# Extra identity matmuls of TensorE in steps of the RWKV inverse

**Trace summary.** How to read it: one execution, slowest core, us unless ns; L and a number is a source line. 1 busy time by engine, 2 the same in 40 slices (tenths; PEclk the granted TensorE clock), 3 DMA queues, 4 the chain that set the end, 5 groups by cost and what they waited for, 6 DMA issues and landing times.

```text
span 2217.0 us, 76758 instructions; the slowest of 8 cores (2177.8 to 2217.0 us)
## 1 busy us (share of the span) xinstructions
PE 1646.1 (74%) x33028; PEld 1074.0 (48%) x33028; DVE 1337.5 (60%) x2030; ACT 1381.9 (62%) x2407; POOL 613.9 (28%) x1009
## 2 busy tenths in 40 slices
PE   0577688787787787787787777766626863979998
PEld 0345555555555555555556665555413431434553
DVE  1565865856766767757757676677523432773754
ACT  2677776877777777777777776656326422553632
POOL 0331331331322322322323222122012384501221
PEclk9787887787797788787798888877658885989999
DMA  5101101001001001001000000000090387902011
GB/s 166 48 22 40 39 5 41 27 16 41 22 22 41 22 22 41 22 22 41 10 34 22 22 22 7 24 5 7 10 292 1 74 123 137 182 10 95 10 58 38
DMA packets 55022, 104.47 MB, mean 47 GB/s; under 512 B 6608, under 2 KB 32720, under 8 KB 54672
## 3 DMA queue, kind: packets, MB, share of 16 engines
q1 hardware_dynamic: 24144, 79.47, 10.4%
q0 software_dynamic: 30528, 19.90, 6.7%
HBM read 107.44 MB, written 11.80 MB: 54 GB/s over the span
## 4 chain that ended last, share of the span: by engine, by line
PE 39%; ACT 21%; DVE 20%; issue 11%; POOL 5%; DMA 3%; SPq 1%; ACTq 0%; POOLq 0%; DVEq 0%
PE pall L568 14%; PE pall L604 9%; PE pall L1818 4%; POOL wu L1297 2%; ACT NL L904 2%; ACT xsq L828 2%; PE pall L626 2%; DVE t L1010 2%; POOL actT L2000 2%; PE pall L579 2%; PE pall L1328 2%; DVE TT L1035 2%; DVE clb L992 1%; DVE At L1008 1%; ACT hd L1871 1%
## 5 line engine op out<-in xcount | busy, mean ns | idle before, releaser
L568 PE MATMUL pall<-uT,w_in_bf 128*128 128x512 bf16 (+2 forms) x1568 | 330.2, 369 | 5.3 <-DVE S L1071 3.5
L904 ACT ACTIVATE NL<-pall 128x1024 bf16<-128x1024 f32 x260 | 251.5, 1019 | 26.4 <-PE pall L604 25.9
L604 PE MATMUL pall<-NL 64*64 64x64 bf16 (+1 forms) x9360 | 215.3, 203 | 59.1 <-ACT NL L904 24.0
L604 PEld LDWEIGHTS pall<-NL 64*64 64x64 bf16 x9360 | 195.5, 120 | 122.3 <-issue 121.2
L568 PEld LDWEIGHTS pall<-uT,w_in_bf 128*128 128x128 bf16 x1568 | 157.4, 105 | 153.4 <-issue 56.7
L1035 DVE TENSOR_TENSOR TT<-pall,TT 128x496 bf16<-128x496 f32 (+4 forms) x325 | 177.7, 580 | 77.4 <-PE pall L604 75.8
L848 ACT ACTIVATE tmp<-pall,pc 128x512 f32<-128x512 f32 (+2 forms) x196 | 118.2, 609 | 156.2 <-PE pall L568 155.2
L1145 POOL COPY carry<-tmp 128x1 f32<-128x1 f32 x196 | 36.3, 185 | 623.3 <-ACT tmp L848 622.9
L1806 PE MATMUL pall<-u2T,wu 128*128 128x384 bf16 (+1 forms) x1056 | 199.7, 351 | 1.7 <-ACT u2T L1859 1.7
L1176 POOL TENSOR_TENSOR TT<-NL,eye 128x512 bf16<-128x512 bf16 x65 | 74.9, 1153 | 302.2 <-DVE NL L1024 302.2
L1806 PEld LDWEIGHTS pall<-u2T,wu 128*128 128x128 bf16 x1056 | 104.0, 99 | 95.0 <-issue 12.0
(11 more groups left out here) (239 smaller groups left out, 3928.5 us busy)
## 6 DMA issues: line engine op xcount, KB each, us to landing
xb<-xl SPq DMA_DIRECT2D x65, 512.0 KB, 4.1
wu<-w_up POOLq DMA_DIRECT2D x176, 64.0 KB, 3.5
hb<-hmid SPq DMA_DIRECT2D x20, 512.0 KB, 3.5
xbc<-xl SPq DMA_DIRECT2D x11, 512.0 KB, 17.6
w_dn_bf<-w_down POOLq DMA_DIRECT2D x22, 256.0 KB, 16.5
hmid<-xrc SPq DMA_DIRECT2D x10, 512.0 KB, 4.3
out<-hb SPq DMA_DIRECT2D x10, 512.0 KB, 2.6
kbuf<-w_in SPq DMA_DIRECT2D x4, 896.0 KB, 5.8
```

What stands on the lines that cost most here:

```text
L568: ins = e.matmul(b[:, 0:W], w_in[:, dk, cc * 128:(cc + 1) * 128], uT[:, dk, 0:W], start=(dk == 0), stop=(dk == 7))
L604: ins = e.matmul(b[sub64(s), to], left[(sub64(s),) + lcol(h)], right[(sub64(s),) + at], start=True, stop=True)
L904: ins = e.activation(out=NL[x][n][:, :, :, :].rearrange("p f z c -> p z f c"), in_=ringR["LN", ch, lev].rearrange("p z (f c) -> p z f c", ...
```

**Timings so far.**

| | us |
|---|---|
| median of 3 (2211.48 to 2221.83) | 2216.05 |
| the profiled execution, its own time | 2218.59 |
| its span, on core 3 | 2217.0 |
| TensorE busy there | 1646.1 (74%) |
| TensorE weight loads | 1074.0 (48%) |
| VectorE busy | 1337.5 (60%) |
| ScalarE busy | 1381.9 (62%) |
| GpSimd busy | 613.9 (28%) |
| chain that ended last | PE 39%, ACT 21%, DVE 20%, issue 11% |

**Reference program.**

```python
def rwkv7_step(S, inp):
    r, w, k, v, a, b = inp
    sa = jnp.einsum('bhij,bhj->bhi', S, a)
    S = S * w[:, :, None, :] + sa[..., None] * b[:, :, None, :] + v[..., None] * k[:, :, None, :]
    y = jnp.einsum('bhij,bhj->bhi', S, r)
    return S, y
...
    xs = tuple(jnp.moveaxis(t, 1, 0) for t in (r_h, w_h, k_h, v_h, -kk, kk * a_h))
    S0 = jnp.zeros((B, H, N, N), jnp.float32)
    _, y = lax.scan(rwkv7_step, S0, xs)
```

**Patch.** In some steps of the inverse, once the next PSUM bank is taken and before the wait for the operands, TensorE runs 2 to 6 matmuls of the identity on 512 columns of the projection weights into that bank; the products then overwrite it. This is done for the first chunk of a pair only (x == 0). In the T step the bank is taken before the operand waits instead of after them, as in the others. Nothing else changes: the same products, in the same order.

```diff
--- before.py
+++ after.py
@@ -405,6 +405,9 @@
 
         NPIECE = 20
         PAIR_STEPS = 11
+        FILL_FIRST = {6: 3}
+        FILL_SECOND = {4: 2, 5: 2, 6: 3, 7: 3, 8: 4, 9: 4, 10: 6}
+        FILL_FULL = {3: 2, 4: 3, 6: 3, 8: 2, 9: 3, 10: 2}
 
         def pairs_of(t):
             return [(t, j, [c for c in (2 * j, 2 * j + 1) if c < SBS[t][1]]) for j in range((SBS[t][1] + 1) // 2)]
@@ -609,6 +612,13 @@
                 b = ringR.take(q, key, (freed, fkey))
                 psig.done(fill(b, left, lcol, right, rcol, first, last), fkey)
 
+            def filler(bank, t, j, k, x):
+
+                if x == 0:
+                    todo = FILL_FULL if is_full(t) else FILL_SECOND if j == 1 else FILL_FIRST
+                    for n in range(todo.get(k, 0)):
+                        e.matmul(bank, ident[:, :], w_in[:, n, 0:512], start=True, stop=True)
+
             def delta(pr, k):
                 t, j, par, cs = pr
                 p = t % 2
@@ -643,16 +653,17 @@
                     o = lev % 2
                     for x, c in enumerate(cs):
                         ch = ch0 + c
-                        if lev == 0:
-                            q.wait_ge(*m_NL[ch])
-                        else:
-                            q.wait_ge(*l_L[ch, lev - 1])
                         if lev < 4:
                             b = ringR.take2(q, ("LN", ch, lev), (l_L, (ch, lev)))
+                            filler(b[:, 0, :], t, j, k, x)
+                            q.wait_ge(*(l_L[ch, lev - 1] if lev else m_NL[ch]))
                             fill(b[:, 1, :], N_[x][o], f3, L_[x][o], f3)
                             p_L2.done(fill(b[:, 0, :], L_[x][o], f3, N_[x][o], f3), (ch, lev))
                         else:
-                            blocks(("L2", ch, lev), N_[x][o], f3, L_[x][o], f3, p_L2, l_L, (ch, lev), 0, 32)
+                            b = ringR.take(q, ("L2", ch, lev), (l_L, (ch, lev)))
+                            filler(b, t, j, k, x)
+                            q.wait_ge(*l_L[ch, lev - 1])
+                            p_L2.done(fill(b, N_[x][o], f3, L_[x][o], f3, 0, 32), (ch, lev))
                     if lev < len(cs):
                         ch = ch0 + cs[lev]
                         q.wait_ge(*m_Ak[ch])
@@ -663,25 +674,27 @@
                     o, n = lev % 2, 1 - lev % 2
                     for x, c in enumerate(cs):
                         ch = ch0 + c
+                        b = ringR.take(q, ("T", ch, lev), (l_T, (ch, lev)))
+                        if lev == 4:
+                            filler(b, t, j, k, x)
                         q.wait_ge(*l_L[ch, lev])
-                        if lev == 0:
-                            q.wait_ge(*m_T0[ch])
-                        else:
-                            q.wait_ge(*l_T[ch, lev - 1])
-                        blocks(("T", ch, lev), L32[x] if lev == 4 else L_[x][n], f3, TT[x], f3, p_T, l_T, (ch, lev), *span(lev))
+                        q.wait_ge(*(l_T[ch, lev - 1] if lev else m_T0[ch]))
+                        p_T.done(fill(b, L32[x] if lev == 4 else L_[x][n], f3, TT[x], f3, *span(lev)), (ch, lev))
                 if k == 9:
                     for x, c in enumerate(cs):
                         ch = ch0 + c
+                        b = ringR.take2(q, ("TU", ch), (e_TU, ch))
+                        filler(b[:, 0, :], t, j, k, x)
                         q.wait_ge(*l_T[ch, 4])
                         q.wait_ge(*e_W1[ch])
-                        b = ringR.take2(q, ("TU", ch), (e_TU, ch))
                         fill(b[:, 0, :], TT[x], f3, A_tok[x], h1)
                         p_TU.done(fill(b[:, 1, :], TT[x], f3, W1[x], h1), ch)
                 if k == 10:
                     for x, c in enumerate(cs):
                         ch = ch0 + c
+                        b = ringR.take2(q, ("M", ch), (e_M, ch))
+                        filler(b[:, 0, :], t, j, k, x)
                         q.wait_ge(*e_TU[ch])
-                        b = ringR.take2(q, ("M", ch), (e_M, ch))
                         for h in range(8):
                             hp, hf = h // 2, h % 2
                             for s in range(2):
```

**After the run.** Change in run time: -0.81%.

| | before | changed |
|---|---|---|
| median, us | 2216.05 | 2199.32 |
| lowest and highest | 2211.48 to 2221.83 | 2194.82 to 2202.62 |
| ratio, 95% interval | | 0.9919 (0.9900 to 0.9938) |
| span of core 3, us | 2217.0 | 2189.7 |
| its granted clock, whole span | 0.827 | 0.884 |

The kernel is 0.8% faster, 17 us. On core 3 the RWKV pass ends 32 us earlier, of which 4 us lie ahead of the first pair, where the change does nothing yet, and the rest of the kernel takes 630 us where it took 625. In some executions of every kernel one die has a lower granted clock than the other and takes longer (in one of the kernel before, core 4 at 0.805 and core 0 at 0.867, 2283.57 us in all); they are left out of the ratios, which makes some intervals wide and leaves one run without any.

What follows compares the result with a forecast made beforehand. No engine was taken as full: the RWKV pass is a chain of handoffs, TensorE's part set by its clock. Return 4.5 us less cost 2.2, over 14 superblocks, 32 us, puts core 3 near 2185; predicted 2194 us, range 2165 to 2228.

Steps and rivals of the forecast that it cites:

- No engine is full: RWKV pass: TensorE, ScalarE and VectorE hand the inverse's steps to each other; TensorE's part of the chain depends on granted clock.
- The clock is 0.50 after a stretch with waits: Core 3: clock 1.00 in one stretch, then 0.50 in two that follow and end on waits.
- The matmuls in the two stretches at 0.50 halve: Core 3: 7.5 us of matmuls would halve, half counted on the chain, 1.9 us; next superblock's start gains about 0.7 us.
- Two thirds of the second pair's 24 extra matmuls are hidden: Second pair of a large superblock: extra matmuls take 5.4 us at the high clock, two thirds hidden in waits, 1.8 us paid.
- The projections after step 6 of the first pair: Sixteen projection matmuls go from 5.47 to 3.61 us if their clock holds, a return of 1.9 us.
- 2.3 us net per large superblock: Core 3: return 4.5 us less cost 2.2 us, over each of 14 large superblocks, 32 us.
- The five full superblocks are even: Core 3's five small superblocks: extra matmuls counted as neither gain nor loss.
- Core 0 and its like set the floor: Core 0, without large superblocks, at 2185.7 us, gains a few us less there; the gain shows only in part.
- The way to the other side: Extra matmuls at 0.45 us delay ready operands; half of 453 on core 3, about 2250 us; slower given 0.20.

**Why the prediction was right, and where a term was wrong.**

The main cause of the 0.8%: in the second pair (the last two chunks) of each large superblock the extra identity matmuls keep TensorE's granted clock up (low for 7.0 us of a pair instead of 19.0, mean of cores 3 and 7), and the pair takes 37.53 us instead of 39.06. With the matmuls in second pairs alone the ratio was 0.9957 (0.9925 to 0.9990) and the RWKV pass on these cores 20.1 us shorter, of 29.5 us; with the earlier taking of the bank but no matmuls it was 1.0007 (0.9953 to 1.0062). That it is the clock is shown in the kernel before as well: the part of a second pair from the last level's copy to the copy of the T products took 7.2 us in the 2 of 24 pairs in which the clock was mostly high there (0.86 in one) and 8.7 to 9.9 us in the others (9.49 us at 0.50 in one); with the extra matmuls it takes 7.2 to 7.3 us in 19 of the 24. No run held the clock by itself.

- *No engine is full, and what TensorE adds depends on its clock.* Right in direction, but VectorE is close to full in second pairs, 35.16 of 38.86 us. That 12 us less of low clock in a second pair brought only 1.5 us fits this; no run made VectorE's work shorter to test it.
- *The clock is 0.50 after a stretch with waits, and the matmuls will hold it.* Right. In the last third of a second pair the clock went from 0.53 to 1.00. The Trainium skill, "TensorE: Matmul & The Clock Gate", section "What's actually happening", puts it so: "the default state is throttled, and activity releases the throttle." This case's trace agrees: the clock of core 3 went from 0.82 to 0.90 (from 60 to 1500 us, the RWKV pass) by matmuls that do no work.
- *The matmuls in the two stretches at 0.50 halve, half of that on the chain, 1.9 us; and the next superblock's start gains 0.7 us.* Near. From the last level's copy to the copy of the T products an ordinary second pair takes 7.63 us instead of 9.19, 1.6 us less, and from there to the next superblock's first copy 3.43 instead of 4.16, 0.7 us less.
- *Two thirds of the second pair's 24 extra matmuls are hidden, 1.8 us paid.* The cost was less. They are not all free: in step 4 the queue waits 1.88 us (in one pair) ahead of the two extra matmuls, which then run for 0.59 us in front of ready work, and the time from the first to the second level's copy grew from 5.35 to 6.18 us. No other part of the pair grew by more than 0.03 us. With 24 more per second pair, 76 us of matmuls on core 3, the pass grew by a net 10.8 us, 14%.
- *The projections after step 6 of the first pair go from 5.47 to 3.61 us.* This step failed. They did not get shorter: the sixteen took 5.12 us before and 5.02 us changed, mean of 26 first pairs on cores 3 and 7. One of them in the changed kernel, TensorE on core 3, took 5.72 us, with three extra matmuls ahead of them in step 6:

```profile
772.68 0.81 PE L620 MATMUL pall<-w_in_bf,ident 128*128 128x512 bf16 x3
...
775.88 0.37 PE L562 MATMUL pall<-lo_bf,lut_bf 64*128 64x512 bf16 x1 [0.75 <-ACT lo_bf L866]
...
777.48 0.42 PE L607 MATMUL pall<-NL 64*64 64x32 bf16 x16 [0.48 <-ACT NL L917]
...
780.58 5.72 PE L571 MATMUL pall<-uT,w_in_bf 128*128 128x512 bf16 x16
```

  Between the three and the sixteen TensorE waits twice more for ScalarE, and the clock is down again: 0.63 on average from 776 to 784 us. With all extra matmuls but these three the ratio is 0.9926 (0.9900 to 0.9952), the same. The 1.9 us forecast here was the largest doubtful term of the return.
- *2.3 us net per large superblock, 32 us on core 3.* Measured 1.7 us (44.5 and 39.06 less 44.3 and 37.53 us, for first and second pair), some 22 us over 13 of them. That core 3's pass ended just 32 us earlier is chance: 4 of them lie ahead of the first pair (its first copy starts at 101.82 us instead of 105.75), and some 4 are from full pairs. The sum came out near by two errors that offset: the first pair gave almost nothing, and the matmuls cost less than forecast.
- *The five full superblocks are even.* Slightly wrong: a full pair on cores 3 and 7 takes 67.4 to 67.8 us in the four kernels that have the extra matmuls there and 68.2 to 69.0 in the four that have not, about 1 us each, 5 us over the five. Nor is it so on every core: with those matmuls alone cores 1 and 5 took 10 and 14 us more than before, and the ratio was 1.0028 (0.9992 to 1.0065). Why is open.
- *Core 0 and its like set the floor, so that the gain shows only in part.* Wrong. Over five executions of the changed kernel core 0 took 2167.3 to 2175.4 us, and the slowest was core 3 or 7 in four (2193.2 to 2201.0 us) and core 5 in one (2197.9 us, its longest; on average it took 2185.9). So the gain that shows is that of cores 3 and 7 themselves. They took 2193 us on average, 18 to 23 us less than in the kernel before (means of 2211 to 2216 us in two sets of 11 and 18 executions); the 27 us between the two profiled spans of core 3 are above that, and so are the 29.5 us of the pass, which are from one execution of each kernel.
- *The way to the other side, matmuls in front of ready operands at 0.45 us each.* It exists (step 4) but is small: the 453 extra matmuls on core 3 were busy 129.6 us, 0.29 us each, in a pass that ended 32 us earlier.

The time was forecast at 2194 us and came to 2199.32, inside the range. The mechanism was right; that the number came so near is in part luck, since the return forecast in the first pairs did not come, the cost was overstated, and the cores named as the floor were not the slowest.

**What to carry to other kernels.**

Where an engine with a clock gate waits often in short pieces, matmuls without purpose placed ahead of a wait can pay, if two things are read from the profile first: that the granted clock is low just where real matmuls are on the chain, and that the wait to be filled comes behind the place of insertion in the queue, not ahead of it. A look at the fullest other engine of that stage tells how much room there is: here VectorE was busy 90% of a second pair, and 1.5 of 39 us were won. A higher clock is no gain in itself: in the full pairs of core 0 it rose from 0.81 to 0.89 and a pair took 72.5 us instead of 72.6.

**What the runs showed of the hardware.**

- The clock stood at 0.50 for most of the last 15 us of a second pair although TensorE was busy 10.08 of 14.86 us there and its longest single wait was 2.98 us. With the extra matmuls in it, and with those of steps 4 to 7 ahead, the same part was at 1.00; with those of steps 8 to 10 alone at 0.76. Over 24 second pairs of cores 3 and 7 the clock was low for 92% of the last 14 us before, 4% with the change, and 39% with the matmuls of steps 8 to 10 alone.
- All eight cores ran together, and in every kernel profiled here each core's records of the clock hold only the two levels 0.50 and 1.00.
- 24 extra matmuls of 512 columns per second pair took 6.7 us of busy time (cores 3 and 7, mean of 26 pairs), and the real matmuls of the pair 3.1 us less than before (26.5 to 23.5 us), for 1.5 us of length: of TensorE's own saving about half reached the end.
